# Gate products of a recurrent block as three fp32r products of high and low halves

### Which function is being tuned?

```python
def rglru_block(x, w_in, conv_w, conv_b, w_a, b_a, w_i, b_i, lam, w_out):
    proj = x @ w_in
    xb, gb = jnp.split(proj, [D_RNN], axis=-1)
    xb = causal_dwconv(xb, conv_w, conv_b)                     # 4 taps
    xh = xb.reshape(bsz, s, N_BLOCKS_B, BLOCK_B)               # 8 blocks of 128
    r = jax.nn.sigmoid(jnp.einsum("bsnc,ncd->bsnd", xh, w_a) + b_a).reshape(bsz, s, D_RNN)
    ig = jax.nn.sigmoid(jnp.einsum("bsnc,ncd->bsnd", xh, w_i) + b_i).reshape(bsz, s, D_RNN)
    log_a = -LRU_C * r * jax.nn.softplus(-lam)
    a = jnp.exp(log_a)
    u = jnp.sqrt(-jnp.expm1(2.0 * log_a)) * (ig * xb)
    _, hseq = lax.associative_scan(combine, (a, u), axis=1)    # h = a h + u
    return (hseq * jax.nn.gelu(gb)) @ w_out
```

### Which lines change?

POOL makes high and low halves of the gate weights before it splits the units of `rgx`. ScalarE makes the high half of each convolved block and VectorE the low half, in two buffers each. TensorE's two fp32 products for a block become six fp32r products, which wait for the low half, and TensorE waits for the split weights before `rgx` tile 2.

```diff
--- before.py
+++ after.py
@@ -238,6 +238,10 @@
 
         a = [emb_at]
         emb = place("emb", [P, KT, SEQ], F32, a)
+        w_ai_hi = place("w_ai_hi", [P, KT, 2 * P], F32R, a)
+        w_ai_lo = place("w_ai_lo", [P, KT, 2 * P], F32R, a)
+        conv_hi = place("conv_hi", [P, 2, SEQ], F32R, a)
+        conv_lo = place("conv_lo", [P, 2, SEQ], F32R, a)
 
         banks = [ctx.enter_context(nc.psum_tensor(f"bank{n}", [P, SEQ], F32)) for n in range(8)]
         rows_dram = nc.dram_tensor("norm_rows", (DEPTH, 32, P), F32, kind="Internal").ap()
@@ -273,7 +277,8 @@
             sem(n) for n in ("conv_first", "conv_done", "gelu_done", "h_ready", "h_hi_ready", "h_lo_ready"))
         p_loaded, p_hi_ready, p_lo_ready, gated, emb_added = (
             sem(n) for n in ("p_loaded", "p_hi_ready", "p_lo_ready", "gated", "emb_added"))
-        lru_w_loaded = sem("lru_w_loaded")
+        lru_w_loaded, lru_w_split = sem("lru_w_loaded"), sem("lru_w_split")
+        rg_conv_hi, rg_conv_lo = sem("rg_conv_hi"), sem("rg_conv_lo")
         lam_exp, lam_abs = sem("lam_exp"), sem("lam_abs")
         rg_first, rg_conv, rg_gates, rg_sig, rg_input, rg_sqrt, rg_state, rg_gelu, rg_y = (
             sem(n) for n in ("rg_first", "rg_conv", "rg_gates", "rg_sig", "rg_input", "rg_sqrt", "rg_state",
@@ -390,6 +395,13 @@
             pool.drain()
             pool.sem_inc(consts_set, 1)
             for ph in phases.values():
+                if ph is phases["rgx"]:
+                    pool.wait_ge(lru_w_loaded, 16)
+                    for m in range(0, KT, 2):
+                        pool.tensor_scalar(w_ai_hi[:, m:m + 2, :], w_ai[:, m:m + 2, :], 1.0, 0.0, ALU.mult, ALU.add)
+                        pool.drain()
+                        pool.tensor_tensor(w_ai_lo[:, m:m + 2, :], w_ai[:, m:m + 2, :],
+                                           w_ai_hi[:, m:m + 2, :].bitcast(F32), ALU.subtract).then_inc(lru_w_split, 1)
                 for i in rounds(pool, ph):
                     for r, place_at in enumerate(ph.slots):
                         s = place_at % SLOTS
@@ -844,14 +856,17 @@
 
 
             def rg_gate_products(m):
-                pe.wait_ge(rg_conv, m + 1)
+                pe.wait_ge(rg_conv_lo, m + 1)
                 if m >= 2:
                     pe.wait_ge(rg_sig, m - 1)
                     pe.wait_ge(rg_input, m - 1)
                 bank = 2 + 2 * (m % 2)
-                pe.matmul(banks[bank][:], w_ai[:, m, 0:P], conv_x[:, m % 4, :], start=True, stop=True)
-                pe.matmul(banks[bank + 1][:], w_ai[:, m, P:2 * P], conv_x[:, m % 4, :], start=True,
-                          stop=True).then_inc(rg_gates, 1)
+                for gate in range(2):
+                    to, at = banks[bank + gate][:], slice(gate * P, (gate + 1) * P)
+                    pe.matmul(to, w_ai_hi[:, m, at], conv_hi[:, m % 2, :], start=True, stop=False)
+                    pe.matmul(to, w_ai_lo[:, m, at], conv_hi[:, m % 2, :], start=False, stop=False)
+                    mm = pe.matmul(to, w_ai_hi[:, m, at], conv_lo[:, m % 2, :], start=False, stop=True)
+                mm.then_inc(rg_gates, 1)
 
             def rg_tile(name, m, bank, beside={}):
                 whole_tile(phases[name], 0, m, bank, in_hi, in_lo, beside)
@@ -861,7 +876,7 @@
             rg_tile("rgx", 0, 0, {k: (lambda k=k: pe.wait_ge(x_lo_ready, KT + k + 2)) for k in range(KT - 1)})
             pe.wait_ge(tile_read["gate0"], KT)
             rg_tile("rgx", 1, 1, {k: (lambda m=m: next_block(m)) for k, m in zip((1, 2, 4, 5), (4, 5, 6, 7))})
-            pe.wait_ge(lru_w_loaded, 16)
+            pe.wait_ge(lru_w_split, KT // 2)
             pe.wait_ge(x_tok_ready, 2 * KT)
             for m in range(2, KT):
                 pe.wait_ge(rg_conv, m - 1)
@@ -1156,6 +1171,12 @@
                     dve.drain()
                 dve.sem_inc(rg_conv, 1)
 
+            def rg_conv_low(m):
+
+                dve.wait_ge(rg_conv_hi, m + 1)
+                dve.tensor_tensor(conv_lo[:, m % 2, :], conv_x[:, m % 4, :], conv_hi[:, m % 2, :].bitcast(F32),
+                                  ALU.subtract).then_inc(rg_conv_lo, 1)
+
             def rg_gated_input(m):
                 dve.wait_ge(rg_sig, m + 1)
                 dve.tensor_tensor(drive[:, m % 2, :], banks[3 + 2 * (m % 2)][:], conv_x[:, m % 4, :],
@@ -1182,23 +1203,30 @@
                 dve.tensor_tensor(mix_lo[:, m, :], banks[m][:], mix_hi[:, m, :].bitcast(F32),
                                   ALU.subtract).then_inc(mix_lo_ready, 1)
 
-            for m in range(4):
+            rg_convolve(0)
+            for m in range(1, 4):
                 rg_convolve(m)
+                rg_conv_low(m - 1)
             rg_gated_input(0)
             rg_gated_input(1)
             rg_convolve(4)
+            rg_conv_low(3)
             rg_scan(0)
             rg_scan(1)
             rg_convolve(5)
+            rg_conv_low(4)
             rg_gated_input(2)
             rg_gated_input(3)
             rg_convolve(6)
+            rg_conv_low(5)
             rg_scan(2)
             rg_scan(3)
             rg_gated_input(4)
             rg_gated_input(5)
             rg_convolve(7)
+            rg_conv_low(6)
             rg_scan(4)
+            rg_conv_low(7)
             rg_scan(5)
             rg_gated_input(6)
             rg_gated_input(7)
@@ -1486,14 +1514,28 @@
             rg_conv_first(0)
             for m in range(4, KT):
                 token_block(KT + m, NEXT_BANK[m % 4])
-            for m in range(1, 4):
+            def rg_conv_high(m):
+
+                act.wait_ge(rg_conv, m + 1)
+                if m >= 2:
+                    act.wait_ge(rg_gates, m - 1)
+                act.copy(conv_hi[:, m % 2, :], conv_x[:, m % 4, :]).then_inc(rg_conv_hi, 1)
+
+            rg_conv_high(0)
+            for m in (1, 2):
                 rg_conv_first(m)
+                rg_conv_high(m)
+            rg_conv_first(3)
             for m in range(0, KT, 2):
                 rg_sigmoids(m)
                 rg_sigmoids(m + 1)
+                if m + 3 < KT:
+                    rg_conv_high(m + 3)
                 if m + 4 < KT:
                     rg_conv_first(m + 4)
                 rg_decays(m)
+                if m + 4 < KT:
+                    rg_conv_high(m + 4)
                 if m + 5 < KT:
                     rg_conv_first(m + 5)
             for m in range(KT + 1):
```

### What does the profiler show before the change?

The page is one execution under the profiler, slowest core; times in us unless marked ns, Lnnn a source line. Parts: engine busy times, 40 slices in busy tenths (PEclk is TensorE's granted clock), DMA queues, the critical chain, the costliest instruction groups (busy, mean ns, idle before and its releaser), DMA issues.

```text
span 1277.1 us, 17532 instructions
## 1 busy us (share of the span) xinstructions
PE 1255.3 (98%) x5762; PEld 1015.7 (80%) x5762; DVE 534.2 (42%) x829; ACT 408.5 (32%) x682; POOL 859.7 (67%) x1155
## 2 busy tenths in 40 slices
PE   8999999989999999999999999989999999999998
PEld 5777777778888888888888768878888888888886
DVE  6545545454444444201444374364444343301352
ACT  4344444214343433100144484013343333200041
POOL 7444557709887777777577547918878777777573
PEclk9999999999999999999999999989999999999999
DMA  5111133302222233333243212312222224333221
GB/s 194 68 66 66 56 109 99 106 10 99 99 99 99 99 110 120 109 92 97 75 167 105 83 66 83 125 40 83 102 95 99 99 99 131 115 92 97 76 92 57
DMA packets 57147, 120.59 MB, mean 94 GB/s; under 512 B 3744, under 2 KB 35808, under 8 KB 56592
## 3 DMA queue, kind: packets, MB, share of 16 engines
q1 hardware_dynamic: 56048, 117.45, 27.8%
q10 hardware_dynamic: 1056, 2.58, 0.6%
HBM read 117.83 MB, written 2.20 MB: 94 GB/s over the span
## 4 chain that ended last, share of the span: by engine, by line
PE 95%; DVE 2%; ACT 1%; DMA 1%; DVEq 1%; issue 0%; ACTq 0%
PE bank L424 18%; PE bank L426 18%; PE bank L425 18%; PE bank L443 8%; PE bank L445 8%; PE bank L444 8%; PE bank L704 2%; PE bank L705 2%; PE bank L709 2%; PE bank L541 1%; PE bank L528 1%; PE bank L508 1%; PE bank L452 1%; PE bank L510 1%; PE bank L460 1%; PE bank L582 0%
## 5 line engine op out<-in xcount | busy, mean ns | idle before, releaser
L410 POOL TENSOR_TENSOR w_lo<-stage,w_hi 128x256 fp32r<-128x256 f32 x800 | 593.3, 772 | 29.5 <-issue 1.5
L404 POOL TENSOR_SCALAR w_hi<-stage 128x1024 fp32r<-128x1024 f32 x200 | 211.5, 1057 | 177.7 <-PE bank L445 77.3
L424 PE MATMUL bank<-x_hi,w_hi 128*128 128x512 f32 x704 | 274.6, 390 | 0.0
L426 PE MATMUL bank<-x_hi,w_lo 128*128 128x512 f32 x704 | 274.2, 390 | 0.0
L425 PE MATMUL bank<-x_lo,w_hi 128*128 128x512 f32 x704 | 274.2, 389 | 0.0
L426 PEld LDWEIGHTS bank<-x_hi,w_lo 128*128 128x128 f32 x704 | 132.2, 188 | 27.6
L424 PEld LDWEIGHTS bank<-x_hi,w_hi 128*128 128x128 f32 x704 | 132.3, 188 | 27.1
L425 PEld LDWEIGHTS bank<-x_lo,w_hi 128*128 128x128 f32 x704 | 132.3, 188 | 27.1
L1090 DVE SCALAR_TENSOR_TENSOR tmp<-bank,cols,tmp 128x511 f32<-128x511 f32 x88 | 66.0, 750 | 209.9 <-ACT tmp L1363 198.9
L402 POOL TENSOR_TENSOR waiter<-waiter 128x1 f32<-128x1 f32 x101 | 21.7, 215 | 186.7 <-PE bank L426 124.8
L443 PE MATMUL bank<-w_hi,h_hi 128*128 128x512 f32 x352 | 137.5, 391 | 0.0
(11 more groups left out here) (177 smaller groups left out, 1786.2 us busy)
## 6 DMA issues: line engine op xcount, KB each, us to landing
stage<-w_square SPq DMA_DIRECT2D x163, 512.0 KB, 3.2
stage<-w_down SPq DMA_DIRECT2D x44, 512.0 KB, 3.7
rows<-norm_rows SPq DMA_DIRECT2D x4, 1024.0 KB, 5.5
outT<-x SPq DMA_DIRECT2D x8, 256.0 KB, 2.0
x<-xT SPq DMA_DIRECT2D x3, 512.0 KB, 6.8
p_in<-pT ACTq DMA_DIRECT2D x2, 512.0 KB, 3.2
w_ai<-w_lru SPq DMA_DIRECT2D x1, 1024.0 KB, 8.0
stage<-w_square ACTq DMA_DIRECT2D x1, 512.0 KB, 7.2
```

Of the source, the lines that this page charges most:

```text
L404: whole = pool.tensor_scalar(high[:, s, :], stage[:, s, :], 1.0, 0.0, ALU.mult, ALU.add)
L410: piece = pool.tensor_tensor(low[:, s, to], stage[:, s, to], high[:, s, to].bitcast(F32), ALU.subtract)
L424: pe.matmul(out, w_hi[:, s, c:c + P], m_hi, start=first, stop=False)
L426: return pe.matmul(out, w_lo[:, s, c:c + P], m_hi, start=False, stop=last)
```

### What were the times without the change?

| what | value |
| --- | --- |
| time, median of 3 | 1279.55 us |
| the profiled execution: time, span | 1278.79 us, 1277.1 us |
| TensorE busy | 1255.3 us (98%) |
| POOL, VectorE, ScalarE busy | 859.7, 534.2, 408.5 us |
| chain that ended last, TensorE's share | 95% |
| mean granted clock | 0.996 |
| granted clock from 1272 to 1277 us, TensorE busy there | 0.92, 0.24 us |

### Did it help?

Change in run time: +0.79%.

The kernel with the change takes 1290.07 us (median of 6 runs, 1287.94 to 1291.35) against 1279.92 us: ratio 1.0079, 95% interval 1.0066 to 1.0092, so 10.1 us slower (8.4 to 11.8). It was forecast slower, 1288.3 us in a range of 1285.8 to 1291.0, and the time lies in the range.

The account below looks back on a forecast made before the run. The prediction took TensorE as the bound, nearly gapless, and added 7.8 us for the later tile and 1.0 us for the clock to 1279.55: 1288.3 us, range 1285.8 to 1291.0.

Parts of the forecast that it names:

- Cheaper products, 0.35 us for each of eight blocks: TensorE's gate products in the recurrent block: six at 1.37 us replace two fp32 at 1.71 us, 2.8 us fewer on the path.
- the early savings: Savings of the blocks before block 7 on TensorE, claimed already lost in shorter waits for VectorE.
- POOL's split hides: POOL's split of the gate weights lands while POOL is units ahead of TensorE, so it adds no time.
- The chain through ScalarE and VectorE: Block 7's high-half cast delays decays to near 758.6, its low half to near 767.8; TensorE's later tile starts 7.8 us later.
- The way out that it named: Block 7's convolution ends before ScalarE reaches its cast, waits vanish, 2.8 us kept: 1276.8 us; faster by over 0.2% given 0.05.
- The half clock, put at 1 us: TensorE's stall of about 8 us may lower the granted clock for a while; 1 us added.
- The sum: Whole kernel: 1279.55 + 7.8 + 1.0 = 1288.3 us; slower by over 0.2% given 0.92.

### Why was the prediction right?

**The main cause.** TensorE was made to wait for the halves of block 7, the last of the eight channel blocks, whose two casts stand in bad places in two in-order lists. ScalarE's high-half cast of block 7 stood ahead of the decays of blocks 4 and 5 but needed VectorE's last convolution, so ScalarE stood still for 3.12 us and all that hangs on the decays came later; VectorE's low half stood behind the scan of block 4, which needs those decays. TensorE, the bound of the kernel, stood still for 7.08 us before the gate products of block 7. With block 7 alone left in fp32 and uncast, the kernel was only 0.16% slower than before (0.07 to 0.25%), where the full change was 0.79% slower (0.66 to 0.92%).

- **Cheaper products, 0.35 us for each of eight blocks.** Right for the products: 1.71 us fell to 1.36. With the tile behind them it was 0.41 us (7.21 to 6.80 from one block's products to the next). But the savings do not add up on the path. With the casts left out, and products of ready data, the stretch from block 0's products to the third `rgg` tile shortened by 1.07 us, not 2.8, as TensorE's waits grew from 1.59 to 3.37 us. The prediction had the early savings lost, and lost they were, but in longer waits for VectorE and not, as it says, in shorter ones: in the changed kernel block 4's products started 29.86 us after block 0's, exactly as before (29.05 us with the casts left out), and the wait ahead of them had grown from 0.87 to 2.49 us. With the casts left out the time fell by 2.6 us (1.4 to 3.7); what the clock elsewhere has in this is open.
- **POOL's split hides.** Right: no wait for POOL in the block.
- **The chain through ScalarE and VectorE.** The prediction had the high-half cast of block 7 hold the decays until the convolution was done, and the low half come behind the scan. Right in mechanism, and tested at both ends: with the low half moved ahead of the scan the kernel was 0.32% slower than before in place of 0.79%, with the high half moved behind the decays 0.46%. The way out that it named, a convolution done before ScalarE reaches the cast, did not come about: ScalarE stood still for 3.12 us. The forecast times (decays near 758.6, low half near 767.8) came 2.4 and 2.5 us later, at 761.02 and 770.26. Of this, 1.31 us had come before the block, and 1.0 us is the half clock behind block 4's products: the tile that feeds block 7's convolution took 7.03 us in place of 5.45. In the kernel with the high half moved, alike until then, this tile ran at full pace and the convolution began at 757.03 in place of 758.04. The Trainium skill (TensorE: Matmul & The Clock Gate, Architectural detail) says that the queues of ScalarE and VectorE are strictly first in, first out; the trace agrees, with 3.12 us before a cast whose successors had their inputs.
- **A wait that was missed.** There are three late waits, of 2.49, 1.83 and 7.08 us. The first is that of the lost savings. The second was not foreseen: block 6's low half stands on VectorE behind the convolution of block 7 (758.04 to 760.43), so block 6's products started at 761.29, 47.16 us after block 0's, where before it was 44.34. The 7.08 us wait behind it hides its price here. With block 7 left in fp32 the wait is still there, at 2.68 us, and the third `rgg` tile starts 1.00 us later after block 0's products than before, the time being 2.0 us longer (0.9 to 3.2).
- **The half clock, put at 1 us.** The term that was mis-sized. In the profiled execution it held up block 7's convolution by 1.0 us, as said, and block 7's products with the tile behind them took 9.68 us where full pace takes 6.81, 2.9 us: together 3.9 us. The windows of the changed kernel show it (busy time of TensorE, weight load, VectorE, ScalarE and POOL, then granted clock, DMA share and GB/s):

```profile
762.00:763.00 1.00, 1.00 (x5) 0.43 (x3) 0.00 (x0) 0.99 (x2) 1.00 (x2) 0.74 0.00 0
...
764.00:768.00 4.00, 0.00 (x0) 0.00 (x0) 1.01 (x2) 3.91 (x6) 0.00 (x0) 0.50 0.38 131
...
772.00:774.00 2.00, 2.00 (x6) 1.54 (x6) 1.52 (x2) 0.72 (x2) 0.00 (x0) 0.50 0.00 0
774.00:776.00 2.00, 2.00 (x6) 1.56 (x5) 0.69 (x1) 1.89 (x4) 0.00 (x0) 0.50 0.00 0
776.00:778.00 2.00, 2.00 (x10) 1.62 (x9) 0.00 (x0) 1.99 (x3) 0.00 (x0) 0.96 0.00 0
```

  At the granted clock 0.50 products started every 0.43 us, at 1.00 every 0.227 us. 0.50 is the lower of the two levels, 1.2 and 2.4 GHz, and it lasted until 776 us, though TensorE was busy again from 770.31. The clock had fallen before the long wait, while TensorE worked on block 6's products behind the wait of 1.83 us. With 28 extra products in the long wait it fell at the same place, but rose while they ran: the products of block 7 started about when they had and ran at full pace. That kernel was 0.64% slower than before in place of 0.79%, with intervals that overlap, so it is the trace that shows the effect and not the time. The Trainium skill (TensorE: Matmul & The Clock Gate, What's actually happening) says that the throttled state is the default and activity releases it; the trace agrees, as the clock stayed at 0.50 through the idle time and rose only with TensorE at work.
- **The sum.** The third `rgg` tile started at 779.99 in place of 766.92, 13.07 us later. Less the 1.31 us from before the block and the 3.9 us of the half clock, 7.9 us are left, against 7.8 in the forecast. So the path was right in size too, and the clock 2.9 us short in this execution. At 1291.35 us it is the slowest of the six and lies outside the range. The median, 1.8 us over the forecast, lies inside: that goes with the clock, as the two fastest executions, 1287.94 and 1288.94 us, had a mean clock of 0.993, and the others 0.988 or 0.989. That the range held with a clock's term of this size left out of it is in part luck.

### What carries over to other kernels?

A cheaper instruction on the bound engine pays only if its new inputs come no later. For each new conversion, ask what stands behind it in its engine's in-order list while it waits, and what stands ahead of it in the list of the engine that finishes it. The last blocks of a software pipeline are the ones to check, since the distances that hid the cast in the steady state are gone there. A wait on a TensorE that is otherwise gapless can cost more than its length, by the half clock behind it.

### What did the runs show of the hardware?

The same wait may or may not be followed by the half clock. The changed kernel and the one with the high half of block 7 moved are alike up to block 4's products, and both waited 2.49 us before them, which started at 743.99 and 743.98 us. These are the same window of both, the changed kernel first:

```profile
745.00:749.00 4.00, 4.00 (x12) 3.15 (x11) 2.69 (x4) 3.93 (x6) 0.92 (x2) 0.57 0.38 131
```

```profile
745.00:749.00 4.00, 4.00 (x19) 3.31 (x18) 2.68 (x4) 3.93 (x6) 0.92 (x2) 1.00 0.37 131
```

The first ran at a mean clock of 0.57 and started 12 products there, the second at 1.00 and started 19. The place of the fall differs too. Around the wait for block 7's low half, the changed kernel's clock had fallen before the wait; with the fp32 products put back it fell within the wait of 6.90 us (0.79 from 764 to 765 us, then 0.50); with the high half moved it fell behind the wait of 3.26 us (0.54 from 766 to 768 us). Executions of one kernel differ as well: those of the changed kernel took 1287.9 to 1288.9 us at a mean clock of 0.993, and 1289.9 to 1291.4 at 0.988 and 0.989.

An fp32 product costs less than four fp32r products: 1.71 / 2 = 0.855 us, against 4 x 0.227 = 0.91. The Trainium skill (FP8 and Floating Point Precision, TensorE Precision Notes) gives true fp32 as four passes through the array; the trace has only two records for each fp32 product and does not show the passes one by one, but the time agrees with four of 0.214 us each, an estimate from 0.855. So three fp32r products for one fp32 product save 0.17 us of 0.855, about a fifth; with what the tile behind gains it is 0.41 / 2 = 0.205 us.
